# The first two modulation slabs in column halves, their loads on two queues

## The chip, the cores and the metric

One Trainium2 chip; the same program runs on its 8 cores, each on its own data. The metric is the device time of the slowest core in microseconds (us). Each core has TensorE (PE in the rows; PEld is its weight load), VectorE (DVE), ScalarE (ACT), GpSimd (POOL) and SyncE (SP), which only issues transfers here. A lower-case q behind an engine's name (SPq, ACTq) marks what its queue issues.

## What is computed

One decoder layer for a prompt of 1024 tokens and, on each core, one sample sequence of 8 new tokens with a paged cache of 1024 old ones. What matters here is its beginning:

```python
mod = (silu(c) @ ada_w + ada_b)[:, None, :]          # c: (1, 1024), ada_w: (1024, 6 * 1024)
sh1, sc1, g1, sh2, sc2, g2 = split(mod, 6)
h = x * (1 + sc1) + sh1                              # the modulated input
z = h @ w_in                                         # queries, keys, values, gates and more from one projection
```

Behind it come attention with forget gates, a gated convolution, pooling, an output projection, a layer norm, a gated MLP and a second layer norm. Each core works out the keys and values of all 1024 prompt tokens, and everything else for its own 128 prompt tokens and its 8 sample tokens.

## The kernel before

The matrix `ada_w` is stored as 12 slabs of 8 x 128 rows by 512 columns (2048 KB). The first four slabs hold shift and scale for the first layer norm's input, each for two blocks of 128 channels: columns 0 to 255 for block 2j, columns 256 to 511 for block 2j + 1. They use two buffers, `slab[0]` and `slab[1]`, so slabs 2 and 3 wait until TensorE has used slabs 0 and 1 (semaphore `slab_used`, counted once a block).

The keys are accumulated over 8 steps k, one for each block of 128 channels. A step needs:

- the modulation of block k: `slab_rows(k)` on TensorE (L1055 to L1069: 8 matmuls of 256 columns from half a slab), a copy of the row by ScalarE (L499), `slab_sum(k)` on TensorE (L1071 to L1077, L1076), which needs `selc` of VectorE (L697; made from the identity `ident`, and behind the bias operations L694 and L695 that need `vec`), and the bias added by VectorE (L706)
- the key weights: `wkraw`, loaded for two steps at a time (L363), and their high part by ScalarE (L511)
- the input chunk k: `hx[:, k]`, loaded from `x` (L366), modulated by ScalarE (L517) and VectorE (L720), and split into a high and a low part by VectorE (L724, L730)
- 21 key matmuls (L1081) in three passes of 7; between the first and the second pass stands `slab_rows(k + 1)`, in the middle of the second `slab_sum(k + 1)`.

The order of the work is written out by hand, engine by engine, with waits on semaphores. SyncE issues the big loads in one queue: slab 0 in two parts of 4 row blocks each (all columns), then for j = 0 to 3: slab j (from j = 1), key weights for steps 2j and 2j + 1, chunks 2j and 2j + 1; then the first half of the value weights (`wvraw`, L369), the slab of index 4 (L355) and many small loads. The issue of slab 2 waits for `slab_used` 2, and all behind it on the queue wait with it.

ScalarE issues the conditions `ct` (L489) and the vectors `vec` (L490) on its own queue, then takes silu of `ct`; its loop runs `slab_rows(k)`, `key_weights_high(k)`, `modulate(k)`. GpSimd issues the load of the identity (L411), then clears some constants, the first of which (`meanw`, L412) TensorE waits for: it then does `WARM_UP` matmuls that nobody reads (L1084, L1085), `slab_rows(0)`, `slab_sum(0)`, `WARM_KEYS` = 8 more such matmuls (L1089), and the loop over k. An fp32 matmul stands in the trace as two instructions.

Of the kernel before, what the change touches and what calls it, by code (L numbers as in the profile page):

```python
# [25 lines left out]
P = 128  # L26
NCORES = 8
D = 1024
KD = D // P
# [41 lines left out]
SLAB_BUFS = 2  # L71
# [10 lines left out]
C_ID, C_TRI, C_INV, C_MNEW, C_FLAG, C_IOP, C_IOH = 0, 128, 256, 256 + NT * N, 264 + NT * N, 265 + NT * N, 266 + NT * N  # L82
# [44 lines left out]
KEY_ORDER = (0, 1, 2, 3, 6, 4, 5, 7)  # L127
KSAM_T_AT = 8
ADA_T_LAG = 6
WARM_UP = 36  # L130
WARM_KEYS = 8


# [12 lines left out]
def build(nc, a, out):  # L146
    with ExitStack() as ctx:
# [32 lines left out]
        cst = S("cst", [P, NCST])  # L180
# [31 lines left out]
        ident = cst[:, C_ID:C_ID + P]  # L212
# [10 lines left out]
        slab = [R(f"slab{i}", [P, KD, 4 * P]) for i in range(SLAB_BUFS)]  # L223
# [66 lines left out]
        def modcol(t, c):  # L290
            j, i = ADA_AT[t]
            return mod[:, j, i, c:c + 1]

        names = """c_in vec_in id_in cst_in bf_in xown_in st_in ptab_in blk_in pw_in slab0_in slab1_in first_in  wv0_in wv1_in
            wk0_in wk1_in wk2_in wk3_in x0_in x1_in x2_in x3_in x4_in x5_in x6_in x7_in
            slot0 slot1 slot2 slot3 slot4 slot5 w_used bias_done slab_used ada_sum consts bank_zero selc_done c_silu modrow_done mod_tr mod_done
            ax_done hp_done hs_done own_done hhi_done hlo_done wkhi_done wklo_done wvhi_done wvlo_done
# [8 lines left out]
        s = {n: ctx.enter_context(nc.semaphore(n)) for n in names}  # L306
        x_in = [s[f"x{k}_in"] for k in range(KD)]
        slot_in = [s[f"slot{i}"] for i in range(NSLOT)]
        slab_in = [s[f"slab{i}_in"] for i in range(SLAB_BUFS)]
        wv_in = [s["wv0_in"], s["wv1_in"]]  # L310

        def chunk_view(c):
            kind = c[0]
            v = slot[SLOT[c]]
            if kind == "br":
                return v[:, :].rearrange("p (k n) -> p k n", k=NT)
            if kind == "dn":
                return v[:, 0:2 * D].rearrange("p (k n) -> p k n", k=2)
            return v[:, :].rearrange("p (k n) -> p k n", k=KD)
# [12 lines left out]
        def used(*c):  # L332

            return s["w_used"], CHUNK_AT[c] + 1

        block = ctx.enter_context(nc.Block())


        @block.sync
        def _(sp):  # L340
            def load(c):
                i = SLOT[c]
                if CHUNK_BEFORE[c] is not None:
                    sp.wait_ge(*used(*CHUNK_BEFORE[c]))
                elif i == E0:
                    sp.wait_ge(s["ks_done"], 1)
                    sp.wait_ge(s["wklo_done"], KD)
                elif i == L0:
                    sp.wait_ge(s["v_done"], KD + 1)
                elif i == L1:  # L350
                    sp.wait_ge(s["s_done"], H)
                elif i >= L2:
                    sp.wait_ge(s["ss_done"], 1)
                    sp.wait_ge(s["ov_done"], 1)
                sp.dma_start(chunk_view(c), a[c[0]][c[1]]).then_inc(slot_in[i], 16)  # L355

            def load_slab(j):
                if j >= SLAB_BUFS:
                    sp.wait_ge(s["slab_used"], 2 * (j - SLAB_BUFS + 1))
                sp.dma_start(slab[j % SLAB_BUFS][:, :, :], a["ada"][j]).then_inc(slab_in[j % SLAB_BUFS], 16)  # L360

            def load_key_weights(k):
                sp.dma_start(wkraw[:, :, k:k + 2, :], a["wk"][:, :, k:k + 2, :].rearrange("i p k n -> p i k n")).then_inc(s[f"wk{k // 2}_in"], 16)  # L363

            def load_x(k):
                sp.dma_start(hx[:, k, :], a["x"][k]).then_inc(x_in[k], 16)  # L366

            def load_wv(i):
                sp.dma_start(wvraw[i][:, :, :], a["wv"][:, :, i * VF:(i + 1) * VF]).then_inc(wv_in[i], 16)  # L369


            for i in range(2):
                sp.dma_start(slab[0][:, 4 * i:4 * i + 4, :], a["ada"][0][:, 4 * i:4 * i + 4, :]).then_inc(s["first_in"], 16)
            for j in range(KD // 2):
                if j:
                    load_slab(j)
                load_key_weights(2 * j)
                load_x(2 * j)
                load_x(2 * j + 1)
            load_wv(0)  # L380
            load(("ada", 4))
            sp.dma_start(cst[:, P:NCST], a["cst"][:, P:NCST]).then_inc(s["cst_in"], 16)
            sp.dma_start(bfor[:, :], a["bfor"].to_broadcast([P, H])).then_inc(s["bf_in"], 16)
            sp.dma_start(ptab[:, :], a["ptab"].to_broadcast([P, NPG])).then_inc(s["ptab_in"], 16)
            for g in range(NPG):
                sp.dma_start(pages[2 * H * g:2 * H * (g + 1), 0:1], a["ptab"][0:1, g:g + 1].to_broadcast([2 * H, 1])).then_inc(s["pages_in"], 16)
                sp.dma_start(within[2 * H * g:2 * H * (g + 1), :], a["cst"][0:2 * H, C_IOP:C_IOP + 2]).then_inc(s["within_in"], 16)
                sp.dma_start(pages[H * g:H * (g + 1), 1:2], a["ptab"][0:1, g:g + 1].to_broadcast([H, 1])).then_inc(s["pages_in"], 16)
            sp.dma_start(u[:, :, CST + OWN:CST + OWN + CST], a["st_conv"]).then_inc(s["st_in"], 16)
            sp.dma_start(pext[:, :, HALO + OWN:HALO + OWN + PST], a["st_pool"]).then_inc(s["st_in"], 16)  # L390
            load(("ada", 5))
            sp.wait_ge(s["k_done"], KBANKS)
            load_wv(1)
            for c in LOADS[2:]:
                load(c)
                if c == ("cv", 2):
                    sp.wait_ge(s["lf_in"], 16)
                    for g in range(NPG):
                        sp.dma_start(lfall[:, g * PAGE:(g + 1) * PAGE], lfpage[g * H:(g + 1) * H, :]).then_inc(s["lfp_in"], 16)
            for i in range(4):  # L400
                sp.wait_ge(s["y_done"], i + 1)
                sp.wait_ge(s["y2_done"], i + 1)
                sp.dma_start(out["y"][:, 2 * i:2 * i + 2, :], merged[:, 2 * i:2 * i + 2, :]).then_inc(s["out_y"], 16)
            sp.wait_ge(s["out_y"], 64)
# [3 lines left out]
        def _(pool):  # L408
            G = nc.gpsimd
            link = Links(pool, s["pool_link"])  # L410
            pool.dma_start(ident, a["cst"][:, C_ID:C_ID + P]).then_inc(s["id_in"], 16)  # L411
            G.memset(meanw[:, :], 1.0 / D).then_inc(s["consts"], 1)  # L412
            G.memset(eps[:, :], EPS).then_inc(s["consts"], 1)
            G.memset(zt[:, :, :], 0.0).then_inc(s["consts"], 1)
# [52 lines left out]
            for i in range(KD // 2):  # L467
                j = 6 + i
# [17 lines left out]
        def _(act):  # L486
            A = nc.scalar
            link = Links(act, s["act_link"])
            act.dma_start(ct[:, :, :], a["c"]).then_inc(s["c_in"], 16)  # L489
            act.dma_start(vec[:, :], a["vec"]).then_inc(s["vec_in"], 16)  # L490

            act.wait_ge(s["c_in"], 16)
# [2 lines left out]
            def slab_rows(k):  # L495
                act.wait_ge(s["slab_used"], k + 1)
                if k:
                    act.wait_ge(s["mod_tr"], k)
                A.copy(modrow[:, :], ps[:, 7, 0:2 * P]).then_inc(s["modrow_done"], 1)  # L499
# [9 lines left out]
            def key_weights_high(k):  # L509
                act.wait_ge(s[f"wk{k // 2}_in"], 16)  # L510
                A.copy(wkhi[:, :, k, :], wkraw[:, :, k, :]).then_inc(s["wkhi_done"], 1)  # L511

            def modulate(k):

                act.wait_ge(x_in[k], 16)
                act.wait_ge(s["mod_done"], k + 1)
                A.activation(hx[:, k, 0:HALF], hx[:, k, 0:HALF], ACT.Identity, bias=modcol(SH1 + k, 0),  # L517
                             scale=modcol(SC1 + k, 0)).then_inc(s["hp_done"], 1)
                act.wait_ge(s["hs_done"], 2 * k + 2)
                A.copy(hown[:, k, :], hx[:, k, X0:T]).then_inc(s["own_done"], 1)  # L520
# [4 lines left out]

            for k in range(KD):
                slab_rows(k)
                key_weights_high(k)
                modulate(k)
            value_weights_high(0)  # L530
# [19 lines left out]
            for q in range(VGROUPS):  # L550
# [3 lines left out]
                i, b, at = q // (KD + 1), q % (KD + 1), q % VBANKS  # L554
# [121 lines left out]
            for i in range(4):  # L676
                k = 2 * i + 1
# [338 lines left out]
        def _(pe):  # L1016
# [37 lines left out]

            def slab_rows(k):  # L1055

                if k < 2:
                    pe.wait_ge(s["first_in"], 32)
                else:
                    pe.wait_ge(slab_in[k // 2 % SLAB_BUFS], 16 * ((k // 2 + 1) // SLAB_BUFS))  # L1060
                if k:
                    pe.wait_ge(s["mod_done"], k)
                else:
                    pe.wait_ge(s["bank_zero"], 1)
                    pe.wait_ge(s["c_silu"], 1)
                for r in range(KD):
                    g = r % 4
                    m = mm(ps[32 * g:32 * g + 2, 7, 0:2 * P], ct[:, r, :], slab[k // 2 % SLAB_BUFS][:, r, 2 * P * (k % 2):2 * P * (k % 2 + 1)], start=r < 4, stop=r >= 4)  # L1068
                m.then_inc(s["slab_used"], 1)  # L1069
# [13 lines left out]
            pe.wait_ge(s["consts"], 1)  # L1083
            for i in range(WARM_UP):  # L1084
                mm(ps[:, 6, 0:P], meanw[:, :], meanw[:, :], start=True, stop=True)  # L1085
# [18 lines left out]
            k = KD - 1  # L1104
# [35 lines left out]
            for q in range(VGROUPS):  # L1140
                i, b, at = q // (KD + 1), q % (KD + 1), q % VBANKS
# [405 lines left out]
```

## Time and profile before

| what | us |
| --- | --- |
| median of 3 runs (lowest 437.47, highest 508.33) | 438.33 |
| profiled execution, its own time | 439.52 |
| its span on core 3, the slowest | 437.7 |
| its spans on the other cores | 431.5 to 435.5 |

The span goes from a core's first instruction to its last; the execution's own time has what lies around it too. The page of the profile names TensorE busy for 421.3 us (96%) of core 3's span, VectorE for 202.5, ScalarE for 88.4, GpSimd for 33.0. Its chain of the work that ended last is 90% TensorE and 4% the transfer of the input chunks. Queue q1 (SyncE's) moves 102.77 of 109.70 MB.

### The profile page before, as it was taken

Reading aid. Unit: us, or ns where it says so; the run is one execution under the profiler, and the core shown is the slowest. Engines: PE = TensorE matmul, PEld = TensorE weight load, DVE = VectorE, ACT = ScalarE, POOL = GpSimd, SP = SyncE. Lnnn points to the kernel's source line nnn. Section 1 sums busy time; section 2 is a strip of 40 time slices with the busy share of each in tenths; the row PEclk is TensorE's granted clock in tenths of the full one; section 3 lists DMA queues with packets and bytes.
Section 4 is the critical chain, followed back from the end, with each engine's and each line's share of the span. In section 5 each row is a group of like instructions: output and inputs, shape, how many; then the busy total and the mean of one; then the engine's idle time right before and its main releaser. Section 6 shows DMA issues by size and latency. Waiting matters only on the chain.

```text
span 437.7 us, 8333 instructions; the slowest of 8 cores (431.5 to 437.7 us)
## 1 busy us (share of the span) xinstructions
PE 421.3 (96%) x3631; PEld 391.4 (89%) x3631; DVE 202.5 (46%) x391; ACT 88.4 (20%) x187; POOL 33.0 (8%) x69
## 2 busy tenths in 40 slices
PE   7699999999999999999999999999999999999992
PEld 7467668999999999879997999998999999999992
DVE  0336358999875844693672553327550000000035
ACT  1123327521115230233014120004000000000004
POOL 1000000000001003403420000204000000000000
PEclk9879999999999999999999999999999999999999
DMA  7999982604963998706999999999944999998001
GB/s 196 287 286 318 289 307 34 261 16 187 346 224 99 350 307 312 280 1 259 308 356 314 326 332 334 344 326 344 344 168 124 341 319 320 329 336 347 1 1 51
DMA packets 16453, 109.70 MB, mean 251 GB/s; under 512 B 3752, under 2 KB 6384, under 8 KB 9760
## 3 DMA queue, kind: packets, MB, share of 16 engines
q1 hardware_dynamic: 14496, 102.77, 69.4%
q0 software_dynamic: 1008, 4.92, 3.4%
q10 hardware_dynamic: 912, 1.47, 1.0%
q8 instruction: 29, 0.48, 0.5%
q14 instruction: 8, 0.07, 0.1%
HBM read 107.37 MB, written 1.75 MB: 249 GB/s over the span
## 4 chain that ended last, share of the span: by engine, by line
PE 90%; DMA 4%; DVE 3%; ACT 2%; issue 1%; SPq 0%; DVEq 0%
PE ps L1193 28%; PE ps L1392 17%; PE ps L1163 12%; PE ps L1081 11%; PE ps L1404 9%; DMA hx<-in_x 4%; PE ps L1369 2%; PE ps L1068 2%; PE ps L1245 2%; PE ps L1232 1%; PE ps L1045 1%; PE ps L1336 1%; ACT sq L662 1%; DVE pt L872 1%; ACT L664 1%
## 5 line engine op out<-in xcount | busy, mean ns | idle before, releaser
L1193 PE MATMUL ps<-hown,slot 128*128 128x136 f32 (+2 forms) x704 | 84.9, 280 | 0.0
L1193 PEld LDWEIGHTS ps<-hown,slot 128*128 128x128 f32 x704 | 83.5, 189 | 0.7 <-issue 0.6
L1392 PE MATMUL ps<-h,slot 128*128 128x136 f32 x640 | 75.9, 279 | 0.0
L1392 PEld LDWEIGHTS ps<-h,slot 128*128 128x128 f32 x640 | 74.9, 190 | 0.2 <-issue 0.2
L991 DVE TENSOR_TENSOR ff<-ps,sil 128x272 f32<-128x272 f32 x11 | 4.9, 442 | 93.6 <-PE ps L1392 84.9
L1404 PE MATMUL ps<-ff,slot 128*128 128x136 f32 x352 | 42.6, 279 | 0.0
L1404 PEld LDWEIGHTS ps<-ff,slot 128*128 128x128 f32 x352 | 41.6, 190 | 0.0
L1163 PE MATMUL ps<-wvhi,hhi 128*128 128x260 f32 x128 | 36.8, 287 | 0.0
L771 DVE SCALAR_TENSOR_TENSOR slot<-slot,ct 128x512 f32<-128x512 f32 x49 | 36.6, 746 | 0.0
L771 DVE SCALAR_TENSOR_TENSOR adasum<-slot,ct,adasum 128x512 f32<-128x512 f32 x49 | 36.6, 746 | 0.0
L1163 PE MATMUL ps<-wvhi,hlo 128*128 128x260 f32 x128 | 36.3, 283 | 0.0
L1163 PE MATMUL ps<-wvlo,hhi 128*128 128x260 f32 x128 | 36.1, 282 | 0.0
L1163 PEld LDWEIGHTS ps<-wvhi,hhi 128*128 128x128 f32 x128 | 24.1, 188 | 0.7 <-issue 0.7
L674 ACT ACTIVATE sil<-ps 128x272 f32<-128x272 f32 x11 | 4.4, 397 | 100.8 <-PE ps L1392 93.3
L1163 PEld LDWEIGHTS ps<-wvhi,hlo 128*128 128x128 f32 x128 | 24.1, 188 | 0.0
L1163 PEld LDWEIGHTS ps<-wvlo,hhi 128*128 128x128 f32 x128 | 24.1, 188 | 0.0
L1081 PE MATMUL ps<-hhi,wkhi 128*128 128x512 f32 x64 | 19.1, 423 | 3.1 <-DVE hhi L724 3.1
L1081 PE MATMUL ps<-hhi,wklo 128*128 128x512 f32 x64 | 21.5, 425 | 0.0
L1081 PEld LDWEIGHTS ps<-hhi,wkhi 128*128 128x128 f32 x64 | 12.8, 203 | 6.5 <-issue 3.5
L1081 PE MATMUL ps<-hlo,wkhi 128*128 128x512 f32 x64 | 18.5, 395 | 0.0
L1081 PEld LDWEIGHTS ps<-hhi,wklo 128*128 128x128 f32 x64 | 11.4, 195 | 5.5 <-issue 3.7
L1193 PE MATMUL ps<-merged,slot 128*128 128x136 f32 x128 | 15.2, 279 | 0.0
(228 smaller groups left out, 525.3 us busy)
## 6 DMA issues: line engine op xcount, KB each, us to landing
slot<-in_gu SPq DMA_DIRECT2D x11, 2048.0 KB, 19.4
slot<-in_ada SPq DMA_DIRECT2D x8, 2048.0 KB, 9.9
slot<-in_g SPq DMA_DIRECT2D x6, 2048.0 KB, 11.6
slot<-in_dn SPq DMA_DIRECT2D x11, 1024.0 KB, 17.7
slab<-in_ada SPq DMA_DIRECT2D x3, 2048.0 KB, 14.2
slot<-in_cv SPq DMA_DIRECT2D x3, 2048.0 KB, 10.1
slot<-in_br SPq DMA_DIRECT2D x3, 2048.0 KB, 17.0
hx<-in_x SPq DMA_DIRECT2D x8, 516.0 KB, 16.9
```

The source lines that it names most:

```text
L662: A.activation(sq[:, 2 * i:2 * i + 2, :], r[:, 2 * i:2 * i + 2, :], ACT.Square).then_inc(s["sq_done"], 1)
L674: A.activation(sil[i % 2][:, :, :], pair(4 + 2 * (i % 2), N), ACT.Silu).then_inc(s["sil_done"], 1)
L771: V.scalar_tensor_tensor(out=to, in0=w[:, k, :], scalar=ct[:, k, c:c + 1], in1=to, op0=ALU.mult, op1=ALU.add).then_inc(s["ada_sum"], 1)
L991: V.tensor_tensor(ff[i % 2][:, :, :], pair(5 + 2 * (i % 2), N), sil[i % 2][:, :, :], ALU.mult).then_inc(s["ff_done"], 1)
L1068: m = mm(ps[32 * g:32 * g + 2, 7, 0:2 * P], ct[:, r, :], slab[k // 2 % SLAB_BUFS][:, r, 2 * P * (k % 2):2 * P * (k % 2 + 1)], start=r < 4, ...
L1081: return mm(ps[:, n, :], w[:, p // 2, k, (p % 2) * P:(p % 2 + 1) * P], x[:, k, c * HALF:(c + 1) * HALF], start=start, stop=stop)
L1163: m = mm(ps[0:x.shape[2], at, 0:VF], x[:, k, :], w[:, k, :], start=k == 0 and n == 0, stop=k == KD - 1 and w is wvlo[i])
L1193: m = mm(o, w[:, k, t * P:(t + 1) * P], x[:, k, :], start=k == 0, stop=k == depth - 1)
L1245: m = mm(ps[ROWS[j], 6 + p % 2, 0:OWN], val[:, b, h * HD:(h + 1) * HD], pt[j][:, b, :], start=b == 0, stop=b == KD - 1)
L1369: m = mm(ps[:, 4 + t // 2, (t % 2) * N:(t % 2 + 1) * N], w[:, k, t * P:(t + 1) * P], h2[:, k, :], start=False, stop=k == KD - 1 and t % 2 ...
L1392: m = mm(ps[:, b, (t % 2) * N:(t % 2 + 1) * N], w[:, k, t * P:(t + 1) * P], h2[:, k, :], start=k == 0, stop=k == KD - 1)
L1404: m = mm(ps[:, t // 2, (t % 2) * N:(t % 2 + 1) * N], w[:, k, t * P:(t + 1) * P], ff[i % 2][:, k, :], start=False, stop=i == FFC - 1 and t ...
```

## The change

The first two slabs are loaded in four halves by columns, one for each block, and each half has a semaphore of its own. The first half's row blocks 0 to 3 go first on SyncE's queue, its row blocks 4 to 7 on ScalarE's; the second half is split in the same way, and ScalarE issues its part after it has copied the first row. Halves 2 and 3 go whole on SyncE's queue. The first input chunk stands ahead of the key weights, and the halves are spread between chunks and key weights. The identity goes from GpSimd's queue to ScalarE's, ahead of the half slab and the vectors. `WARM_UP` goes from 36 to 30. Where a piece of a transfer is one contiguous run, a half slab has pieces of 256 columns (1 KB) where the parts of slab 0 had 8 KB and slab 1 had 16 KB a partition.

```diff
-WARM_UP = 36
+WARM_UP = 30
...
+        def load_half(eng, k, r0, r1):
+            cols = slice(2 * P * (k % 2), 2 * P * (k % 2 + 1))
+            eng.dma_start(slab[k // 2][:, r0:r1, cols], a["ada"][k // 2][:, r0:r1, cols]).then_inc(s[f"half{k}_in"], 16)
...
             def load_slab(j):
-                if j >= SLAB_BUFS:
-                    sp.wait_ge(s["slab_used"], 2 * (j - SLAB_BUFS + 1))
+                sp.wait_ge(s["slab_used"], 2 * (j - SLAB_BUFS + 1))
...
-            for i in range(2):
-                sp.dma_start(slab[0][:, 4 * i:4 * i + 4, :], a["ada"][0][:, 4 * i:4 * i + 4, :]).then_inc(s["first_in"], 16)
-            for j in range(KD // 2):
-                if j:
-                    load_slab(j)
+            load_half(sp, 0, 0, 4)
+            load_x(0)
+            load_key_weights(0)
+            load_half(sp, 1, 0, 4)
+            load_x(1)
+            load_half(sp, 2, 0, KD)
+            load_key_weights(2)
+            load_x(2)
+            load_half(sp, 3, 0, KD)
+            load_x(3)
+            for j in range(2, KD // 2):
+                load_slab(j)
                 load_key_weights(2 * j)
                 load_x(2 * j)
                 load_x(2 * j + 1)
...
-            pool.dma_start(ident, a["cst"][:, C_ID:C_ID + P]).then_inc(s["id_in"], 16)
...
             act.dma_start(ct[:, :, :], a["c"]).then_inc(s["c_in"], 16)
+            act.dma_start(ident, a["cst"][:, C_ID:C_ID + P]).then_inc(s["id_in"], 16)
+            load_half(act, 0, 4, KD)
             act.dma_start(vec[:, :], a["vec"]).then_inc(s["vec_in"], 16)
...
             for k in range(KD):
                 slab_rows(k)
+                if k == 0:
+                    load_half(act, 1, 4, KD)
                 key_weights_high(k)
                 modulate(k)
...
             def slab_rows(k):
-                if k < 2:
-                    pe.wait_ge(s["first_in"], 32)
+                if k < 4:
+                    pe.wait_ge(s[f"half{k}_in"], 16 if k >= 2 else 32)
                 else:
-                    pe.wait_ge(slab_in[k // 2 % SLAB_BUFS], 16 * ((k // 2 + 1) // SLAB_BUFS))
+                    pe.wait_ge(slab_in[k // 2 % SLAB_BUFS], 16 * (k // 2 // SLAB_BUFS))
```

## Rows read from the trace of the kernel before

**Rows 1.** Spans and granted TensorE clock of the cores, three of eight
```profile
core 0: 432.0 us, clock 0.999
core 1: 435.4 us, clock 0.996
...
core 3: 437.7 us, clock 0.990
```
**Rows 2.** Chain of waits on core 3, by time: start us, us, what
```profile
2.11 16.26 DMA hx<-in_x
...
20.16 3.33 PE ps L1081 x7
```
**Rows 3.** Timeline of core 3: start us, us, engine, line, what [idle before]
```profile
1.27 0.77 POOL L411 DMA_DIRECT2D cst<-in_cst  x1 [0.83 <-POOLq L1541]
...
2.33 9.96 PE L1085 MATMUL ps<-meanw 128*128 128x128 f32 x72 [2.33 <-POOL eps L413]
...
13.06 1.04 PE L1068 MATMUL ps<-slab,ct 128*2 128x256 f32 x16 [0.78 <-DMA slab<-in_ada]
13.24 0.17 DVE L694 TENSOR_SCALAR vec<-vec 128x8 f32<-128x8 f32 x1 [12.10 <-DMA vec<-in_vec]
...
20.16 3.33 PE L1081 MATMUL ps<-hhi,wkhi 128*128 128x512 f32 x7 [3.06 <-DVE hhi L724]
```
**Rows 4.** Timeline of core 0, 12.5 to 19.2 us
```profile
12.99 1.04 PE L1068 MATMUL ps<-slab,ct 128*2 128x256 f32 x16
...
14.37 0.62 ACT L511 CAST wkhi<-wkraw 128x512 fp32r<-128x512 f32 x1
...
15.51 0.81 ACT L517 ACTIVATE hx<-hx,mod 128x512 f32<-128x512 f32 x1 [0.52 <-DVE mod L706]
...
17.27 1.86 PE L1081 MATMUL ps<-hhi,wkhi 128*128 128x512 f32 x7 [0.24 <-DVE hhi L724]
```
**Rows 5.** Busy us by engine and PEclk: core 3, twice; then core 7
```profile
8.00:10.00 2.00, 2.00 (x21) 2.00 (x19) 0.00 (x0) 0.22 (x1) 0.00 (x0) 1.00 0.97 277
...
20.00:22.00 2.00, 1.84 (x5) 1.49 (x5) 1.75 (x3) 0.00 (x0) 0.00 (x0) 0.50 0.96 352
...
17.00:19.50 2.50, 0.04 (x1) 0.00 (x0) 1.53 (x4) 1.10 (x2) 0.00 (x0) 1.00 1.11 368
```
**Rows 6.** Timeline of core 1, 43 to 50 us: the fifth step
```profile
44.81 0.82 ACT L517 ACTIVATE hx<-hx,mod 128x512 f32<-128x512 f32 x1 [1.04 <-DMA hx<-in_x]
...
46.57 1.86 PE L1081 MATMUL ps<-hhi,wkhi 128*128 128x512 f32 x7
```
**Rows 7.** Core 1, issues at 0.75, 1.18, 1.64, 3.41, 4.19: KB, us to landing
```profile
ct<-in_c ACTq DMA_DIRECT2D x1, 8.0 KB, 8.3
...
slab<-in_ada SPq DMA_DIRECT2D x1, 1024.0 KB, 11.6
...
wkraw<-in_wk SPq DMA_DIRECT2D x1, 512.0 KB, 14.3
...
hx<-in_x SPq DMA_DIRECT2D x1, 516.0 KB, 16.0
...
slab<-in_ada SPq DMA_DIRECT2D x1, 2048.0 KB, 21.6
```
**Rows 8.** Core 1, issues at 23.45, 37.80, 38.34: KB, us to landing
```profile
hx<-in_x SPq DMA_DIRECT2D x1, 516.0 KB, 21.3
...
hx<-in_x SPq DMA_DIRECT2D x1, 516.0 KB, 20.4
...
wvraw<-in_wv SPq DMA_DIRECT2D x1, 1040.0 KB, 23.6
```
**Rows 9.** DMA issue of the fifth chunk on core 3, at 27.11 us
```profile
hx<-in_x SPq DMA_DIRECT2D x1, 516.0 KB, 16.7
```
**Rows 10.** SyncE's issues on core 0, 35 to 47 us: start us, us
```profile
35.67 1.49 SPq L369 DMA_DIRECT2D wvraw<-in_wv  x1
37.21 9.27 SPq L355 DMA_DIRECT2D slot<-in_ada  x1
```

More of the change, by code:

```diff
@@ L292, in modcol @@
             return mod[:, j, i, c:c + 1]
-        names = """c_in vec_in id_in cst_in bf_in xown_in st_in ptab_in blk_in pw_in slab0_in slab1_in first_in  wv0_in wv1_in
+        names = """c_in vec_in id_in cst_in bf_in xown_in st_in ptab_in blk_in pw_in slab0_in slab1_in half0_in half1_in half2_in half3_in  wv0_in wv1_in
             wk0_in wk1_in wk2_in wk3_in x0_in x1_in x2_in x3_in x4_in x5_in x6_in x7_in
```

## The prediction

> **What bounds the kernel now.** I read the spans of the cores first [rows 1]: the time is that of the slowest core, core 3 with 437.7 us, while core 0 needs 432.0 us. The profiled execution took 439.52 us, 1.82 us more than core 3's span, and I add those 1.82 us to every span below. It lies 1.19 us above the median of the three runs shown, 438.33 us, and I say at the end how I get from one to the other.
>
> The chain of waits says where a core's time is decided [rows 2]: on core 3 it goes from the issue of the first input chunk (2.11 us) straight to its landing 16.26 us later, and from there (modulated by ScalarE, rounded by VectorE) to the first key matmul at 20.16 us. On core 0 that matmul starts at 17.27 us [rows 4]. Behind it TensorE is busy to the end: core 0 needs 432.0 - 17.27 = 414.7 us from there, core 3 417.5 us. The extra 2.8 us are the clock. TensorE idled for 3.06 us before the keys [rows 3], and then the granted clock stands at 0.50, the 1.2 GHz level, in the stretch 20 to 22 us [rows 5], and the first seven key matmuls take 3.33 us where core 0's take 1.86 us [rows 2, 4]. Core 7 had next to no TensorE work from 17.0 to 19.5 us and kept 1.00, the 2.4 GHz level [rows 5]. So the start of the keys is what differs between these cores, and it hangs on transfers.
>
> The third view decides the size. On core 1, ScalarE waits 1.04 us for an input chunk at 44.81 us, and the key step of that chunk (the fifth, k = 4) starts at 46.57 us [rows 6]. The chunk was issued at 23.45 us and took 21.3 us [rows 8]. At that point core 1 runs at the pace of its transfers, and it ends 435.4 - 46.57 = 388.8 us later.
>
> **The change, part by part.**
>
> *Warm-up.* 36 warm-up matmuls become 30, each two instructions, so 12 instructions fewer. At full pace 21 instructions fill 2.00 us [rows 5], so 1.14 us less. The identity's load leaves GpSimd's queue: its 0.77 us of issue stood ahead of the memset that TensorE waits for [rows 3], so TensorE starts up to 0.77 us earlier. The warm-up of core 3 then ends at 2.33 + 9.96 - 1.14 - 0.77 = 10.4 us, that of core 0, which runs into the slab matmuls at 12.99 us, at 11.1 us. Nothing else waits for GpSimd there.
>
> *First half slab.* Before, the first modulation waits for 2048 KB (both halves of the loop at the top; on core 3 it starts at 13.06 us [rows 3]). After, it waits for 1024 KB on two queues, beside which the first chunk (516 KB) moves. Small loads on ScalarE's queue are served in turn with the large ones of SyncE's: 8 KB of conditions took 8.3 us [rows 7]. So I let the two queues share. Ahead of the last byte of the half slab then lie some 1870 KB (512 + 512 of the half, 72 small, the chunk's 516, some 256 of the key weights) against some 2168 KB before (slab and three small loads, there at about 13.2 us, when VectorE gets the vectors [rows 3]). From about 2 us on at the same rate, the half slab is there at 2 + 11.2 x 1870 / 2168 = 11.7 us on core 3, with chunk, key weights and vectors (2172 KB in all) at 13.2 us. At a faster rate (below) it comes before the warm-up ends, and then the warm-up sets the start.
>
> *From there to the keys.* On core 0 the first slab matmul starts at 12.99 us and the keys at 17.27 us, 4.28 us later [rows 4]. New on that path is ScalarE's issue of the second half slab's upper rows, between its copy of the row and its copy of the key weights. The issue of a load of 1024 pieces took 1.49 us [rows 10]; the new one has 512, and I take 0.6, somewhat under half. The copy of the weights ends at 14.37 + 0.62 = 14.99 us and the next ScalarE work starts at 15.51 us [rows 4], so 0.5 us are covered and I charge 0.1 to 0.3. The vectors, now behind the half slab on ScalarE's queue, can hold VectorE's two bias operations and with them the sum by up to 0.9 us on a slow core (13.2 + 0.4 against 11.2 + 1.5). So keys start at 11.1 + 4.3 + 0.3 = 15.7 us on core 0 (before 17.27) and at about 16.0 us on core 3 (before 20.16), without the idle time that dropped the clock.
>
> *Second half slab.* Its lower rows go behind the key weights on SyncE's queue, its upper rows are only issued at about 13 us. They share with what SyncE has queued: 512 KB of theirs and as much of the other, 1 MB at 0.2 to 0.33 MB/us (rates below), 3 to 5 us, from about 14.3 us. TensorE wants them 1.8 us after the keys begin (its first seven matmuls [rows 4]), at 17.5 to 17.8 us. So it may wait 0 to 2 us, less than core 7's idle stretch at full clock.
>
> *What comes next: the pace of the transfers.* The fifth chunk has the same bytes ahead of it as before: three slabs, three pairs of key weights, five chunks, 10.4 thousand KB. The change only reorders them. If they land as before, core 1's fifth step can't start before 46.57 us, whatever the start: four steps are 414.7 - 388.8 = 25.9 us, and 16.0 + 25.9 = 41.9 us. Its span stays 435.4 us. On core 3 the chunk was issued at 27.11 us and took 16.7 us [rows 9], so it is there at 43.8 us, and with the same 1.78 us to the matmul (46.57 - 44.79 on core 1) the step starts at 45.6 us, and core 3 ends at 45.6 + 388.8 = 434.4 us, 3.3 us earlier. The second half slab's wait disappears in the 3.7 to 4.7 us of slack. So core 1 becomes the slowest: 435.4 + 1.82 = 437.2 us.
>
> *Packets.* The halves move in pieces of 1 KB, where before they were of 8 KB and 16 KB. The nearest row is the value weights, in pieces of 1040 bytes: the last chunk lands at 37.80 + 20.4 = 58.2 us, they at 38.34 + 23.6 = 61.9 us, 1.06 MB in 3.7 us, 0.28 MB/us. The second slab before: from 3.41 + 16.0 = 19.4 to 4.19 + 21.6 = 25.8 us, 2.10 MB, 0.33 MB/us. The first slab: from about 2 to 1.18 + 11.6 = 12.8 us, 0.19 MB/us. The slowest row is the first key weights, 0.52 MB from 12.8 to 1.64 + 14.3 = 15.9 us, 0.17 MB/us [rows 7, 8]. By the value weights, slab one costs 7.5 us in place of 10.8 and slab two 7.5 in place of 6.4: -2.2 us. By the key weights, 12.3 each: +7.4 us. I take -0.5: the nearest row, but only half of the gain on slab one, since part of its slowness may be the start itself and not the pieces.
>
> Sum: 437.2 - 0.5 = 436.7 us, 2.8 us below the profiled execution and 1.6 us below the median. I carry it to the median unchanged, because the term that core 3 had beyond core 1 (437.7 - 435.4 = 2.3 us) is what the profiled execution has over the lowest run (437.47 us), and the change removes it.
>
> **The rivals.**
>
> *The pace of the transfers does not hold them back.* For it: only core 1's wait shows the limit, by a few tenths; the transfers of the first half slabs could be faster, and core 0, with 432.0 us, shows no such wait. Against it: all the bytes are still due. Then every core starts at about 16.2 us and ends 414.7 us later: 430.9 + 1.82 = 432.7 us. The Trainium skill (HBM Reference, Specifications (TRN2)) gives each of two cores that stream at once about 358 GB/s; by that figure 10.6 MB would need about 30 us and the limit would be gone, and this rival hold. Core 1's own rows say 10.6 MB by 44.8 us, about 0.25 MB/us, so I side with the rows and give it less.
>
> *The second half slab's issue holds ScalarE (slower).* An issue can wait long behind many pieces: a load issued after the 1024 pieces of the value weights took 9.27 us to issue [rows 10]. The change queues two such loads on SyncE (half slabs three and four) just when ScalarE issues. If ScalarE has to wait until SyncE's next one is taken, about 20 us, its copy of the key weights and the modulation wait with it: 20 + 0.6 + 1.8 = 22.4 us for the keys, after some 8 us of idle TensorE, so with core 3's 2.8 us for the clock: 414.7 + 22.4 + 2.8 = 439.9, 441.7 us with the rest. It decides where the start, clock included, passes 20.7 us (46.57 - 25.9). Against it: no row shows ScalarE issuing while SyncE is stuck.
>
> *The pieces are slow.* By the key weights' rate: 437.2 + 7.4 = 444.6 us.
>
> *Nothing gained.* The half slab comes no earlier and the warm-up's cut only makes TensorE wait: the keys of core 3 start at 20 us again, 439 us.
>
> **How the numbers follow.** Forecast 0.52, free transfers 0.2, ScalarE held 0.15, slow pieces 0.08, nothing gained 0.05. The likeliest is 436.7 us. The range goes from 432.8 us (free transfers) to 441.0 us, short of the held ScalarE's full price and with all of its milder forms. A change of 2%, about what a measurement of this kernel can tell from none, would be 429.6 or 447.1 us. Neither is reached by a case; I give 0.02 to the lower side and 0.03 to the upper, where slow pieces and a dropped clock would add up.
>
> **What would show it.** Right: TensorE's warm-up starts near 1.6 us and ends near 11 us; keys start near 16 us on all cores at a clock of 1.00; the slowest core waits for the fifth or seventh input chunk, near 45 us. Wrong: the spans of all cores within 1 us of 431 (free transfers), a ScalarE issue of over 2 us ahead of the copy of the key weights, half slabs landing at under 0.2 MB/us, or a start near 20 us.

## The result, and the profile after

The changed kernel takes 449.09 us (median of 8 runs), the kernel before 438.95 us beside it: a ratio of 1.0249, 95% interval 1.0225 to 1.0273. The ratio leaves out the executions in which a die ran at a lower clock (two of these eight, one of the eight before), so it is not the quotient of the two medians. The change is slower. The forecast was 436.7 us with 432.8 to 441.0 us as its range, so both the sign and the range missed. The profiled execution took 450.52 us.

The spans come first, as before [rows 1]. All eight cores now end later than the slowest one did before (437.7 us); four of them:

```profile
core 0: 447.9 us, clock 0.975
core 1: 443.0 us, clock 0.980
...
core 3: 444.2 us, clock 0.978
...
core 6: 442.1 us, clock 0.984
```

The mean granted clock fell too: it was between 0.990 and 0.999 [rows 1] and is now between 0.974 and 0.984. TensorE's timeline on core 0, the slowest, shows where (start, us, engine and line, what, and in brackets the idle time ahead and what ended it; L1099 is the warm-up, L1082 a half slab's rows, L1090 their sum, L1103 the second warm-up, L1095 the first pass of the keys):

```profile
0.99 9.04 PE L1099 MATMUL ps<-meanw 128*128 128x128 f32 x60 [0.99 <-POOL eps L423]
15.86 1.89 PE L1082 MATMUL ps<-slab,ct 128*2 128x256 f32 x16 [5.83 <-DMA slab<-in_ada]
18.23 1.01 PE L1090 MATMUL ps<-selc,modrow 128*128 128x2 f32 x4 [0.49 <-ACT modrow L511]
19.11 3.61 PE L1103 MATMUL ps<-meanw 128*128 128x128 f32 x16
22.48 1.87 PE L1095 MATMUL ps<-hhi,wkhi 128*128 128x512 f32 x7
31.01 1.89 PE L1082 MATMUL ps<-slab,ct 128*2 128x256 f32 x16 [6.67 <-DMA slab<-in_ada]
...
41.41 1.04 PE L1082 MATMUL ps<-slab,ct 128*2 128x256 f32 x16
```

In the kernel before, the second and third half slab's rows on core 0 stood at

```profile
19.06 1.04 PE L1068 MATMUL ps<-slab,ct 128*2 128x256 f32 x16
...
25.55 1.04 PE L1068 MATMUL ps<-slab,ct 128*2 128x256 f32 x16
```

The warm-up starts 1.34 us earlier than before [rows 3] and ends at 10.03 us. Then TensorE waits 5.83 us for the first half slab and, after one set of seven key matmuls, 6.67 us for the second. Behind either wait the same sixteen slab matmuls take 1.89 us where they took 1.04 us [rows 4]. The windows of core 0 show that as the clock (from and to, length, busy us of PE, PEld, DVE, ACT and POOL, granted clock, DMA share, GB/s):

```profile
8.00:10.00 2.00, 2.00 (x19) 1.84 (x17) 0.00 (x0) 0.00 (x0) 0.00 (x0) 1.00 0.96 155
...
16.00:18.00 2.00, 1.74 (x16) 0.29 (x8) 0.31 (x3) 0.19 (x1) 0.00 (x0) 0.50 0.97 276
...
30.00:32.00 2.00, 0.99 (x12) 0.40 (x16) 0.00 (x0) 0.00 (x0) 0.00 (x0) 0.50 0.38 146
...
36.00:38.00 2.00, 2.00 (x6) 1.61 (x5) 1.84 (x5) 0.96 (x2) 0.00 (x0) 0.50 1.11 385
38.00:40.00 2.00, 2.00 (x7) 1.52 (x7) 1.20 (x2) 0.00 (x0) 0.00 (x0) 0.62 0.99 303
40.00:42.00 2.00, 2.00 (x19) 1.17 (x21) 0.00 (x0) 0.00 (x0) 0.00 (x0) 1.00 0.82 257
```

After a wait the clock stands at 0.50, the 1.2 GHz level, and from 31 us on it stays there for some 8 us although TensorE works without a pause.

These rows account for core 0's 15.9 us (447.9 against 432.0 us). The first half slab's rows start 2.87 us later (15.86 against 12.99 us). From there to the keys it takes 6.62 in place of 4.28 us: 2.34 us of clock. From the keys to the second half's rows it is 8.53 in place of 1.79 us: 6.74. From there to the third half's 10.40 in place of 6.49 us: 3.91 of clock. The sum is 15.86 us. On every core the second wait is 4.9 to 7.9 us, and from the start of the keys to the end it takes 422.3 to 425.4 us, where core 0 before took 414.7 us. The first wait is 2.5 to 6.2 us, and the keys start at 16.8 to 22.5 us. Of the cores 0 and 1, 2 and 3, 4 and 5, 6 and 7, one of each two has its first rows at 12.0 to 13.4 us and the other at 15.3 to 15.9 us; no run shows why.

The chain of waits names the two transfers (start, us):

```profile
1.69 14.12 DMA slab<-in_ada
17.81 13.15 DMA slab<-in_ada
```

Both are ScalarE's. Its own timeline shows that the second issue holds nobody up:

```profile
17.81 0.37 ACT L511 COPY modrow<-ps 128x256 f32<-128x256 f32 x1 [13.34 <-PE ps L1082]
17.81 0.39 ACTq L341 DMA_DIRECT2D slab<-in_ada  x1
18.24 0.62 ACT L523 CAST wkhi<-wkraw 128x512 fp32r<-128x512 f32 x1
```

ScalarE needs 0.39 us for it, and 512 KB then take 13.15 us to land. At first next to nothing of them moves. Packets, MB and share of the 16 engines' time, for SyncE's queue (q1) and ScalarE's (q10) on core 0, from 18 to 22 us and then from 24 to 27 us:

```profile
q1 hardware_dynamic: 946, 1.22, 107.3%
q10 hardware_dynamic: 2, 0.00, 0.1%
```

```profile
q1 hardware_dynamic: 343, 0.50, 58.8%
q10 hardware_dynamic: 329, 0.33, 39.9%
```

On each of the eight cores it takes 4.1 to 4.9 us, while 1.15 to 1.25 MB of SyncE's move, until the late half has moved five packets. Then, for a while, the two queues move nearly packet for packet.

### The profile page after: what moved, and what is told of

It is laid out like the page before. It is cut to its first block, busy times and chain, and to the rows that moved or that the text cites. A ratio compares the mean times of both kernels' runs of the same rounds, so it can differ in the third digit from the quotient of the medians.

```text
span 447.9 us, 8312 instructions; the slowest of 8 cores (441.4 to 447.9 us)
## 1 busy us (share of the span) xinstructions
PE 424.2 (95%) x3619; PEld 393.5 (88%) x3619; DVE 202.4 (45%) x391; ACT 88.5 (20%) x187; POOL 32.5 (7%) x68
## 4 chain that ended last, share of the span: by engine, by line
PE 88%; DMA 6%; DVE 3%; ACT 1%; issue 1%; ACTq 0%; DVEq 0%
PE ps L1207 27%; PE ps L1406 17%; PE ps L1177 11%; PE ps L1095 11%; PE ps L1418 9%; DMA slab<-in_ada 6%; PE ps L1082 2%; PE ps L1383 2%; PE ps L1259 2%; PE ps L1246 1%; PE ps L1059 1%; PE ps L1350 1%; ACT sq L676 1%; PE ps L1090 1%; DVE pt L886 1%; ACT L678 1%
## 5 line engine op out<-in xcount | busy, mean ns | idle before, releaser
L1095 PE MATMUL ps<-hhi,wklo 128*128 128x512 f32 x64 | 22.6, 444 | 0.0
L1082 PE MATMUL ps<-slab,ct 128*2 128x256 f32 x128 | 10.1, 439 | 12.5 <-DMA slab<-in_ada 12.5
L1095 PE MATMUL ps<-hlo,wkhi 128*128 128x512 f32 x64 | 19.7, 418 | 0.0
L1082 PEld LDWEIGHTS ps<-slab,ct 128*2 128x2 f32 x128 | 2.7, 89 | 17.8 <-DMA slab<-in_ada 13.1
L1095 PE MATMUL ps<-hhi,wkhi 128*128 128x512 f32 x64 | 17.6, 397 | 0.0
L720 DVE TENSOR_TENSOR mod<-ps,vec 128x4 f32<-128x4 f32 x8 | 1.3, 162 | 34.4 <-PE ps L1090 34.4
```

Source lines behind the costliest of these rows:

```text
L1095: return mm(ps[:, n, :], w[:, p // 2, k, (p % 2) * P:(p % 2 + 1) * P], x[:, k, c * HALF:(c + 1) * HALF], start=start, stop=stop)
```

## The experiments

Each kernel is compared with the kernel before on the same chip. Line numbers shift from kernel to kernel, so the rows go by their tiles: `meanw` is a warm-up, `slab,ct` or `half,ct` a half slab's rows, `selc,modrow` their sum, `hhi,wkhi` the first pass of the keys. Three theories for the loss: A, the second half's upper rows are issued too late; B, the runs of 1 KB slow all early transfers; C, the warm-up of 30 ends too early and the clock falls.

| run | ratio to before | 95% interval |
|---|---|---|
| the change | 1.0249 | 1.0225 to 1.0273 |
| e1 second half issued early | 1.0059 | 1.0031 to 1.0087 |
| e2 second half on SyncE | 1.0061 | 1.0035 to 1.0088 |
| e3 warm-up of 60 | 1.0225 | 1.0145 to 1.0304 |
| e4 halves stored whole | 1.0127 | 1.0039 to 1.0215 |
| e5 e1 with a warm-up of 46 | 1.0044 | 1.0027 to 1.0061 |
| e6 before, short runs only | 1.012 | 1.0084 to 1.0156 |
| e7 stored whole, on SyncE, warm-up 42 | 1.0008 | 0.9987 to 1.003 |
| e8 before, the order only | 1.0 | 0.9982 to 1.0018 |
| e9 late half alone | 1.016 | 1.0115 to 1.0204 |
| e10 e7, vectors first | 1.0069 | 1.0049 to 1.0089 |
| e11 e7, first half on SyncE too | 0.9963 | 0.9942 to 0.9984 |
| e12 e11, warm-up 37 | 0.9943 | 0.9919 to 0.9967 |

**e1 and e2, the late issue.** e1:

```diff
             load_half(act, 0, 4, KD)
             act.dma_start(vec[:, :], a["vec"]).then_inc(s["vec_in"], 16)
+            load_half(act, 1, 4, KD)
...
                 slab_rows(k)
-                if k == 0:
-                    load_half(act, 1, 4, KD)
```

> The changed kernel with one line moved: ScalarE issues the second half slab's upper rows at the start, behind the vectors, not after its copy of the first row. Theory A (they are issued too late, behind 2 to 3 MB that SyncE has queued): TensorE's wait ahead of the second modulation (6.7 us on core 0, with about 4 us of half clock behind it) goes, the keys still start at 17 to 22.5 us, so 437 to 441 us. Theory B (pieces of 1 KB are slow, whatever their order): the wait moves to another half slab, 445 us or more. Theory C (the shorter warm-up leaves TensorE idle and its clock low): the idle stretch before the first modulation stays, 443 to 447 us.

e2 takes it off ScalarE's queue altogether (ScalarE's issue of it goes, and TensorE waits for the one load):

```diff
-            load_half(sp, 1, 0, 4)
+            load_half(sp, 1, 0, KD)
...
```

> The changed kernel with the whole second half slab on SyncE's queue, where its lower rows stand. A: the second half is there by about 20 us, no wait of TensorE over 1 us at the second modulation, 436 to 440 us, and the first half slab lands as late as in the changed kernel. B: 445 us or more. C: 443 to 447 us.

Measured: 439.91 and 440.0 us, with 437.49 us before. Either edit takes away nearly 2 of the 2.5%, so A holds for most of the loss. TensorE on core 3 of e1 (L1102 is the second warm-up):

```profile
0.99 8.67 PE L1098 MATMUL ps<-meanw 128*128 128x128 f32 x60 [0.99 <-POOL eps L423]
14.93 1.89 PE L1081 MATMUL ps<-slab,ct 128*2 128x256 f32 x16 [5.26 <-DMA slab<-in_ada]
...
18.18 3.69 PE L1102 MATMUL ps<-meanw 128*128 128x128 f32 x16
21.59 1.90 PE L1094 MATMUL ps<-hhi,wkhi 128*128 128x512 f32 x7
23.42 1.04 PE L1081 MATMUL ps<-slab,ct 128*2 128x256 f32 x16
```

The second half's rows follow without a wait, and from the keys to the end it takes 414.7 to 415.5 us on all cores again. What is left is the first wait and the clock behind it: the keys start at 21.59 us here.

**e3, a longer warm-up alone.** The only edit is 60 in place of 30.

> The changed kernel with 60 warm-up matmuls in place of 30, which fill TensorE until about 16 us. A: the second half slab is as late as before, only the half clock of the first modulation goes: 445 to 449 us. C: 437 to 441 us. B: 447 to 450 us.

The ratio's interval, 1.0145 to 1.0304, holds the change's own; it is wide, so the rows have to decide. The warm-up does its work and the second half takes the gain back; core 4:

```profile
16.97 1.04 PE L1082 MATMUL ps<-slab,ct 128*2 128x256 f32 x16
...
21.25 1.86 PE L1095 MATMUL ps<-hhi,wkhi 128*128 128x512 f32 x7 [0.24 <-DVE hhi L738]
28.57 1.89 PE L1082 MATMUL ps<-slab,ct 128*2 128x256 f32 x16 [5.46 <-DMA slab<-in_ada]
```

The 0.24 us ahead of the keys were there on core 0 before too [rows 4], the rows take 1.04 us and the keys 1.86 us, as at the full clock, and then come 5.46 us of wait at the second half.

**e4, the halves stored whole.** The modulation weights are laid out by half slabs, so that a load moves runs of 4 KB and 8 KB; order and queues stay.

```diff
-            cols = slice(2 * P * (k % 2), 2 * P * (k % 2 + 1))
-            eng.dma_start(slab[k // 2][:, r0:r1, cols], a["ada"][k // 2][:, r0:r1, cols]).then_inc(s[f"half{k}_in"], 16)
+            eng.dma_start(half[k // 2][:, k % 2, r0:r1, :], a["adah"][k][:, r0:r1, :]).then_inc(s[f"half{k}_in"], 16)
```

> The changed kernel with the four half slabs stored half by half, in the input and on the chip, so that a piece is 4 KB (rows split over two queues) or 8 KB and not 1 KB; order, queues and sizes as in the changed kernel. B: the first half is there by 10 to 11 us and the second by 18 us, 433 to 438 us. A: the second half's upper rows still come 8 us or more after their issue, 443 to 449 us. C: 443 to 447 us.

442.21 us, between B's range and A's. The late issue is still there, but its transfer is shorter; chain of waits of core 0:

```profile
1.66 11.28 DMA half<-in_adah
14.36 8.94 DMA half<-in_adah
```

8.94 us in place of 13.15 us, and TensorE waits 1.5 to 5.1 us for it. So B has its share, and A's price depends on B.

**e9, why a late request is slow.** SyncE issues nothing behind the second chunk until the late half is in:

```diff
             load_x(1)
+            sp.wait_ge(s["half1_in"], 32)
             load_half(sp, 2, 0, KD)
```

> The changed kernel with one edit: SyncE issues nothing behind the second input chunk until the whole second half has landed, so that ScalarE's late request has the transfers to itself. Theory A1 (the late half takes 13 us because SyncE's queue already holds some 3 MB that share the engines with it): it lands 3 to 6 us after its issue, like the first 512 KB of the program (4.1 to 4.5 us), TensorE's wait ahead of the second slab's rows falls from 5 to 8 us to 0 to 2 us, something is given back by the loads that now start late, and the time is 440 to 445, a ratio of 1.006 to 1.017. Rival A2 (a request that ScalarE issues in mid-program is slow by itself): it still lands 10 us or more after its issue, the wait stays over 4 us and the time is 449 or more, 1.025 upward.

443.42 us, within A1's forecast. Core 0's chain of waits and, below it, the window from that issue to the landing (columns as above):

```profile
16.79 3.77 DMA slab<-in_ada
```

```profile
16.00:20.50 4.50, 4.03 (x23) 3.29 (x16) 1.90 (x5) 2.10 (x4) 0.00 (x0) 0.50 0.38 123
```

The same request of 512 KB lands in 3.77 us when nothing is queued beside it. In the changed kernel the window of the wait reads

```profile
17.80:31.00 13.20, 6.11 (x27) 5.46 (x27) 3.35 (x6) 2.10 (x4) 0.00 (x0) 0.76 0.97 290
```

which is 13.2 x 290 = 3.8 MB moved while 0.5 MB was waited for. On the eight cores the late half takes 3.7 to 5.2 us in e9 and 12.0 to 13.2 us in the changed kernel. So the request is not slow by itself: it first stands behind, and then shares with, what SyncE had queued and TensorE did not need yet. In e9 its first five packets have moved 1.2 us after the issue (core 0), in the changed kernel after 4.1 to 4.9 us. Why some 1.2 MB of SyncE's go ahead of it is not shown. Part of the gain is given back in e9, since everything behind now starts at 20.6 us (core 0): TensorE waits again behind the second half on every core, by 0.4 to 2.8 us at a time.

**e5, the clock in e1.** WARM_UP 46 in place of 30.

> The changed kernel with the second half's upper rows issued early (as in e1) and a warm-up of 46 multiplications in place of 30. Theory C (what e1 still lost is the clock: its warm-up ends at 9.6 to 10.6 us, TensorE then waits 2.5 to 5.5 us for the first half slab, and on seven cores the stretch from the first slab's rows to the keys takes 6.1 to 6.8 us against 4.3 on the core whose wait was 1.2 us): the warm-up ends near 13 us, that stretch takes 4.3 us on all cores, the keys begin at 16.5 to 19.5 us, and the time falls by 2 to 3 us from e1's 439.9 to about 437.5, a ratio of 0.998 to 1.001. Rival (the clock is not it; the half slab's landing and what comes behind it set the keys' start): it stays at 439 to 441, 1.004 to 1.008.

438.97 us, 1.0044: at the edge of the rival's forecast, so C's 2 to 3 us did not come. On five cores the first half's rows are 4.27 to 4.28 us ahead of the keys, as C said, but each of them then waits again, by 0.5 to 2.2 us, for later transfers. The intervals of e1 and e5 overlap, so C's worth in time isn't shown by this pair; its mechanism is.

**e6, short runs alone.** The kernel before, with the first two slabs as two column halves each on SyncE, in the old order, both waited for:

```diff
-                sp.dma_start(slab[0][:, 4 * i:4 * i + 4, :], a["ada"][0][:, 4 * i:4 * i + 4, :]).then_inc(s["first_in"], 16)
+                load_half(0, i, s["first_in"])
...
```

> The kernel before with one edit: the first two slabs come as two column halves each (runs of 1 KB in place of 8 KB and 16 KB), all on SyncE's queue, in the old order, with the old waits for the whole slab. Theory B (short runs slow the transfers: 3.5 MB had landed on core 0 at 15.7 us before and at 20.5 to 20.7 us in e1 and e2): the first slab lands 3 to 5 us later, near 15 to 17 us, the clock falls in the wait behind the warm-up, the keys begin near 20 to 22 us and the time is 441 to 444, a ratio of 1.008 to 1.015. Rival (the runs' length does not matter; what was late in e1 and e2 came from two queues sharing): the slab lands at 11.5 to 13.5 us as before, and the time is 437 to 438, a ratio of 1.000.

442.19 us against 437.26 us: 4.9 us for the same bytes in the same order (the second slab comes in two loads where it was one). On core 0, where the slab's rows started at 12.99 us [rows 4]:

```profile
2.33 9.71 PE L1094 MATMUL ps<-meanw 128*128 128x128 f32 x72 [2.33 <-POOL eps L420]
16.46 1.89 PE L1077 MATMUL ps<-slab,ct 128*2 128x256 f32 x16 [4.41 <-DMA slab<-in_ada]
```

Seven cores have these rows 1.5 to 3.9 us later than before; core 5 does not (12.96 against 13.50 us), and its span is 432.2 us. So B holds by itself, though not on every core. SyncE is slowed too: its issue of the key weights behind the short runs takes 4.04 us on core 0, before 0.43 us. Whether the length of a run or the gap between runs costs this was not tried.

**e8, the other parts alone.** The kernel before with identity on ScalarE's queue, the first chunk ahead of the key weights, and a warm-up of 42.

> The kernel before without any half slabs, but with the change's other parts: identity on ScalarE's queue, the first input chunk ahead of the first key weights, and a warm-up of 42 (it now starts at 1 us, so that it ends near 12.3 us). Theory (these parts are harmless and worth little): the slab lands at 11.5 to 13.2 us as before, the keys begin at 16.5 to 19.5 us, and the time is 435.5 to 437.5, a ratio of 0.995 to 1.000. Rival (the order of chunk and key weights delays the keys): the keys wait for the key weights, begin past 20 us, and the time is 438.5 or more, over 1.002.

437.59 us, a ratio of 1.0: with the warm-up lengthened for its earlier start, the order and the identity cost and bring nothing that can be measured.

**e7, all three losses taken away.** e4 with e2's edit and a warm-up of 42.

> The changed kernel with the halves stored whole (runs of 4 KB and 8 KB), the whole second half on SyncE's queue in its place behind the first key weights, and a warm-up of 42. If the three losses (late issue, short runs, short warm-up) are all there is: the first half lands at 11.2 to 13.2 us as in e4, the keys begin 4.3 us later, at 15.5 to 17.5 us, no wait for the second half is over 1 us, the rest takes 415 to 416 us, and the time is 434 to 436.5, a ratio of 0.992 to 0.998. Rival (the transfers as a whole bind: what the halves bring early, the second half gives back): the second half is waited for by 1 to 4 us on several cores, and the time is 437 to 440, 1.000 to 1.006.

437.95 us: the loss is gone, but there is no gain either. No core waits for the second half, so the rival's mechanism fell as well, though its time came true. Three cores still start the keys near 20 us; core 7:

```profile
13.10 1.04 PE L1082 MATMUL ps<-half,ct 128*2 128x256 f32 x16 [0.86 <-DMA half<-in_adah]
16.64 0.58 PE L1090 MATMUL ps<-selc,modrow 128*128 128x2 f32 x4 [2.49 <-DVE selc L710]
```

VectorE had waited for the vectors, which stand behind the half slab on ScalarE's queue.

**e10 and e11, which queue.** e10 moves the vectors ahead of that half; e11 leaves ScalarE only the small loads. First e10's edit, then e11's:

```diff
-            load_half(act, 0, 4, KD)
             act.dma_start(vec[:, :], a["vec"]).then_inc(s["vec_in"], 16)
+            load_half(act, 0, 4, KD)
```

```diff
-            load_half(sp, 0, 0, 4)
+            load_half(sp, 0, 0, KD)
...
-            load_half(act, 0, 4, KD)
```

> e7 with the vector constants ahead of the half slab on ScalarE's queue. In e7 the keys began near 17 us on five cores and at 19.6 to 20.1 us on cores 1, 3 and 7, where the constants came last (15.4 to 16.3 us). Theory (the constants, queued behind 512 KB, set those cores' start): they land by 12 us, the keys begin at 16.5 to 18 us on all cores, and the time is 434 to 436, a ratio of 0.992 to 0.997. Rival (the slab's rows or the key weights come just as late there, since the bytes ahead of the keys are the same): the keys still begin near 20 us on two or three cores, and the time is 437 to 438, 0.999 to 1.002.

> e7 with the whole first half on SyncE's queue too, so that ScalarE's queue has only the small loads. Theory (two queues share the engines packet by packet, so that the input chunk and the key weights passed the half slab's upper rows): the half slab lands at 7 to 9.5 us as the first of all, but TensorE's warm-up of 42 ends at 12.3 us anyway; chunk and key weights land at 11 to 14 us, the keys begin at 16 to 18 us on all cores, and the time is 434 to 436, 0.992 to 0.997. Rival (all that the keys need is bound by the bytes and not by their order): the keys begin at 17 to 20 us as in e7 and before, and the time is 437 to 438, 0.999 to 1.002.

e10 is 0.7% slower than before, neither its theory nor its rival. The vectors are early, and now the half slab is late, on core 3:

```profile
16.46 1.89 PE L1082 MATMUL ps<-half,ct 128*2 128x256 f32 x16 [3.38 <-DMA half<-in_adah]
```

In e7 that row starts at 13.99 us. The half's upper rows were issued at 2.14 us, as the last of all that is wanted early, beside 2564 KB on SyncE's queue (a quarter slab, a chunk, key weights and the second half), and took 14.27 us. e11, with one queue, has 435.4 us and a ratio of 0.9963 (0.9942 to 0.9984), and TensorE waits for no transfer ahead of the keys; core 0:

```profile
0.99 11.35 PE L1098 MATMUL ps<-meanw 128*128 128x128 f32 x84 [0.99 <-POOL eps L424]
12.27 1.05 PE L1081 MATMUL ps<-half,ct 128*2 128x256 f32 x16
13.81 0.61 PE L1089 MATMUL ps<-selc,modrow 128*128 128x2 f32 x4 [0.49 <-ACT modrow L511]
14.27 2.03 PE L1102 MATMUL ps<-meanw 128*128 128x128 f32 x16
16.55 1.86 PE L1094 MATMUL ps<-hhi,wkhi 128*128 128x512 f32 x7 [0.24 <-DVE hhi L736]
18.33 1.04 PE L1081 MATMUL ps<-half,ct 128*2 128x256 f32 x16
```

**e12, a shorter warm-up on e11.** 37 in place of 42.

> e11 with a warm-up of 37 in place of 42. In e11 the half slab is in at 6.9 to 8.7 us and the slab's rows start at 11.9 to 13.2 us, as soon as the warm-up ends. Theory (the warm-up's end alone sets the keys' start there): the rows start 1 to 1.2 us earlier, the keys begin at 15 to 16.5 us, the clock stays up, and the time is 434 to 434.8, a ratio of 0.992 to 0.995. Rival (the key weights, at 10.9 to 14.0 us, and the constants take the warm-up's place): the keys begin where they did on most cores, and the time is 435 to 436, 0.995 to 0.998, or worse if the clock falls in the wait.

435.16 us, 0.9943 (0.9919 to 0.9967): the fastest, but its interval overlaps that of e11, and its ratio is in the theory's range while its time is in the rival's. The keys start at 15.3 to 16.6 us, and the slowest core, core 0, waits for a slab and a chunk later on:

```profile
38.92 1.04 PE L1081 MATMUL ps<-slab,ct 128*2 128x256 f32 x16 [1.03 <-DMA slab<-in_ada]
...
43.51 0.81 ACT L529 ACTIVATE hx<-hx,mod 128x512 f32<-128x512 f32 x1 [1.63 <-DMA hx<-in_x]
```

## Why the prediction was wrong, point by point

*Second half slab: this step failed.* It put beside the late 512 KB only as much again of SyncE's ("512 KB of theirs and as much of the other"), so that 1 MB would take 3 to 5 us, and TensorE wait 0 to 2 us. The rate was about right, 0.29 MB/us; the amount was not. Some 1.2 MB of SyncE's went ahead before the late half moved, and 3.3 MB had by the time it was in: chunks, key weights, half slabs three and four. The late part took 13.15 us on core 0, and TensorE waited 4.9 to 7.9 us on the eight cores. The step also took the wait to be short enough for the clock to stay up; the clock fell and cost 3.91 us more on core 0. Together that is 10.65 of core 0's 15.86 us. e1 and e9 show it from both sides: issued early or left alone, the wait is gone.

*Packets: wrong sign.* I took -0.5 us from the value weights' rate. e6 measured +4.9 us, nearer to the +7.4 us of the key weights' rate, which I had as a rival with a chance of 0.08. (e6's 4.9 us hold the clock that fell in the wait as well.) The first slab's slow landing, which I had half put down to the start itself, got slower still in short runs. The prediction did say that slow pieces and a dropped clock would add up beyond 447.1 us; it gave that 0.03.

*First half slab.* 11.7 us on core 3 was forecast; its rows started at 12.73 us there, which is close, but at 15.86 us on core 0, where 11.1 us was forecast. With short runs on two queues, half of the bytes came no earlier than all of them had. In e4, with long runs, the rows started at 11.2 to 13.2 us; in e11, with one queue as well, the half was in at 6.9 to 8.7 us.

*Warm-up.* Its start was forecast at up to 0.77 us earlier and came 1.34 us earlier, so it ended at 10.03 us on core 0, not at 11.1 us. With the late half slab this made a wait of 2.5 to 6.2 us, and on most cores the clock fell. "Nothing gained" had that mechanism, but only for the first half. e3, where a warm-up of 60 left the ratio at 1.0225, shows that it isn't the main cause.

*From there to the keys.* The 4.28 us held where the clock did (core 6 of the changed kernel: 12.47 to 16.75 us); at 1.2 GHz it was 6.62 us. ScalarE's issue was 0.39 us against 0.6, and hidden.

*The pace of the transfers* as the floor at 437.2 us was not reached by the changed kernel, whose keys start too late for it. e12 shows the mechanism (on the slowest core ScalarE waits 1.63 us for a chunk), but as a floor it was too high: e11's cores end at 431.1 to 433.6 us, near the 430.9 us of the rival with free transfers. That rival came near for early loads in good order, which the changed kernel has not. The window of the changed kernel's second wait moved 290 GB/s, and the two from 36 to 38 and 38 to 40 us 385 and 303 GB/s. The Trainium skill's 358 GB/s for each of two streaming cores (HBM Reference, Specifications (TRN2)), weighed there against core 1's 0.25 MB/us, was passed in one of these short windows, but not held over the wait. The bytes named there add up to 10.26 thousand KB (3 x 2048, 3 x 512, 5 x 516), not 10.4, and the profiled execution has 2.05 us over the lowest run (439.52 less 437.47), not 2.3; neither matters beside the miss.

*ScalarE held by its issue.* Refuted as a mechanism: SyncE's own issue took 8.67 us from 15.52 us on, and ScalarE's at 17.81 us took 0.39 us. What was held was the request's data, not the engine.

## What to carry to other kernels

A transfer that is issued late comes behind or beside everything already queued, on whichever queue: count the bytes in flight at its issue, not only its own. Put what is needed first at the head of one queue, and keep the second queue for small loads. When a tile is halved to get it sooner, store the halves whole, since shorter runs can cost more than the halving brings; and set the warm-up's length by the moment its successor's data land.

## What the runs showed of the hardware

In the changed kernel the late request on ScalarE's own queue did not go ahead of SyncE's backlog. Its 512 KB moved next to nothing for 4.1 to 4.9 us, and landed after 12.0 to 13.2 us beside SyncE's loads and after 3.7 to 5.2 us alone (e9). A second queue brought no bandwidth either: e1 and e2, with the second half early on two queues or on one, take 439.91 and 440.0 us. The Trainium skill (DMA: Bandwidth & Descriptors, Rules for kernel authors) says that spreading loads over issuing engines doesn't help bandwidth, as they interleave on the same engines. The trace agrees: from 24 to 27 us the two queues moved 329 and 343 packets.

Runs of 1 KB cost 1.2% in e6. The Trainium skill (DMA: Bandwidth & Descriptors, Specifications) puts the smallest transfer for full rate at 512 bytes. By that the runs of 1 KB would cost nothing, so here the measurement decides.

The clock can fall after TensorE has resumed. On core 5 of e5, after a wait of 2.99 us, the first half's rows ran at full pace, and the second warm-up behind them at about half of it (3.65 us; on core 0 it took 2.03 us). The windows have the granted clock at 1.00 and then at 0.55:

```profile
16.19 1.05 PE L1081 MATMUL ps<-slab,ct 128*2 128x256 f32 x16 [2.99 <-DMA slab<-in_ada]
...
18.21 3.65 PE L1102 MATMUL ps<-meanw 128*128 128x128 f32 x16
```

```profile
16.00:18.00 2.00, 1.32 (x19) 0.59 (x19) 0.31 (x3) 0.70 (x2) 0.00 (x0) 1.00 1.02 354
18.00:20.00 2.00, 2.00 (x11) 2.00 (x12) 1.27 (x4) 1.30 (x3) 0.00 (x0) 0.55 0.94 229
```
